# Other start addresses for the stationary and moving operands of a float32r block pair

## The edit

The two low panels get one piece of memory with two views. `wlo_f` starts 64 bytes before a multiple of 256 bytes (counted from the first tensor), and the feature panels outside the first stage use it; `wlo` starts 64 bytes later, on the multiple, and all other panels use it. A panel is written through the view that its matmuls read. `xT` and `whi` stay on multiples of 256 bytes. Eight words of `act_gap` put `act` 32 bytes past the multiple, and `MOE_SHIFT` does the same for the tiles of the expert jobs (`xg`, `hT`, and what lies among them); the moving chunks of these stages stay on it. `brow`, `sti` and `st` move into or before the gaps, `vT` becomes `vcol`, shorter, and the tensors behind it move up. The work, its order and its waits are as before.

```diff
@@ -31,6 +31,9 @@
 BANK = 512
+LOW_SHIFT = 16
+LOW_STEP = PANEL + 64
+MOE_SHIFT = 8
 ds = bass.ds
...
@@ -132,6 +135,9 @@
+        def here():
+            return -(-nc.sbuf_base // 32) * 32
+
         def sem(name):
...
@@ -139,17 +145,27 @@
         MR = 2 * KT * P + 2 * D + 2 * P + 2 * P + 2 * 2 * ET * P
-        moe_r = nc.alloc_sbuf_tensor_at("moe_r", [P, MR], F32R, offset=arena_at)
-        moe_f = nc.alloc_sbuf_tensor_at("moe_f", [P, BIG - MR], F32, offset=arena_at + 4 * MR)
+        moe_r = nc.alloc_sbuf_tensor_at("moe_r", [P, MR], F32R, offset=arena_at + 4 * MOE_SHIFT)
+        moe_f = nc.alloc_sbuf_tensor_at("moe_f", [P, BIG - MR - MOE_SHIFT], F32, offset=arena_at + 4 * (MR + MOE_SHIFT))
         raw = sb("raw", [P, RING, PANEL])
         whi = sb("whi", [P, 2, PANEL], F32R)
-        wlo = sb("wlo", [P, 2, PANEL], F32R)
+        st = sb("st", [P, 112])
+        low_at = here()
+        sb("low_memory", [P, LOW_STEP + PANEL + LOW_SHIFT], F32R)
+        wlo_f = nc.alloc_sbuf_tensor_at("wlo_f", [P, 2, LOW_STEP], F32R, offset=low_at)
+        wlo = nc.alloc_sbuf_tensor_at("wlo", [P, 2, LOW_STEP], F32R, offset=low_at + 4 * LOW_SHIFT)
+        brow = nc.alloc_sbuf_tensor_at("brow", [P, GROUPS + EXPERTS], F32, offset=low_at + 4 * (PANEL + LOW_SHIFT))
+        sti = nc.alloc_sbuf_tensor_at("sti", [P, 6], I32, offset=low_at + 4 * (PANEL + LOW_SHIFT + 24))
+        xT_at = here()
+        assert (low_at - arena_at) % 256 == 192 and (xT_at - arena_at) % 256 == 0
         xT = sb("xT", [P, KT * 2 * TM], F32R)
         h = sb("h", [P, TOK, D])
+        tmp_at = here()
         tmp = sb("tmp", [P, TOK, D])
         gB = sb("gB", [P, D])
+        sb("act_gap", [P, 8])
         act = sb("act", [P, 2, 2, T], F32R)
-        vT = sb("vT", [P, 6, P])
+        vcol = sb("vcol", [P, 5 * P + 3 * CT + KT])
         ident = sb("ident", [P, P])
...
@@ -159,18 +175,15 @@
         wk = sb("wk", [P, 7 * T])
-        st = sb("st", [P, 104])
-        sti = sb("sti", [P, 6], I32)
-        brow = sb("brow", [P, GROUPS + EXPERTS])
         ps = ctx.enter_context(nc.psum_tensor("ps", [P, 8, BANK], F32))
...
         xT5 = xT[:, 0:KT * BANK].rearrange("p (k c) -> p k c", k=KT)
-        more_raw = nc.alloc_sbuf_tensor_at("more_raw", [P, SLOTS - RING, PANEL], F32, offset=arena_at + 4 * (BIG + (RING + 2 + 2) * PANEL))
-        third = nc.alloc_sbuf_tensor_at("third", [P, 2, PANEL], F32R, offset=arena_at + 4 * (BIG + (SLOTS + 2 + 2) * PANEL))
+        more_raw = nc.alloc_sbuf_tensor_at("more_raw", [P, SLOTS - RING, PANEL], F32, offset=xT_at)
+        third = nc.alloc_sbuf_tensor_at("third", [P, 2, PANEL], F32R, offset=xT_at + 4 * (SLOTS - RING) * PANEL)
         row_scr = xT[:, (SLOTS - RING) * PANEL:(SLOTS - RING) * PANEL + TOK * D]
-        pair = nc.alloc_sbuf_tensor_at("pair", [P, 2, CT, T], F32R, offset=arena_at + 4 * (BIG + (RING + 4) * PANEL + KT * 2 * TM + TOK * D))
+        pair = nc.alloc_sbuf_tensor_at("pair", [P, 2, CT, T], F32R, offset=tmp_at)
         uext = big[:, 0:KT * EXT].rearrange("p (k c) -> p k c", k=KT)
...
@@ -191,10 +204,10 @@
         xg = moe_r[:, 0:2 * KT * P].rearrange("p (o k c) -> p o k c", o=2, k=KT)
-        moe_o = nc.alloc_sbuf_tensor_at("moe_o", [P, 2 * D], F32, offset=arena_at + 4 * 2 * KT * P)
+        moe_o = nc.alloc_sbuf_tensor_at("moe_o", [P, 2 * D], F32, offset=arena_at + 4 * (2 * KT * P + MOE_SHIFT))
         orow, gF = moe_o[:, 0:D], moe_o[:, D:2 * D]
-        tH = nc.alloc_sbuf_tensor_at("tok_h", [P, TOK * D], F32R, offset=arena_at + 4 * 2 * KT * P)[:, :].rearrange("p (t d) -> p t d", t=TOK)
-        tL = nc.alloc_sbuf_tensor_at("tok_l", [P, TOK * D], F32R, offset=arena_at + 4 * (BIG + (RING + 4) * PANEL + KT * 2 * TM + TOK * D))[:, :].rearrange("p (t d) -> p t d", t=TOK)
+        tH = nc.alloc_sbuf_tensor_at("tok_h", [P, TOK * D], F32R, offset=arena_at + 4 * (2 * KT * P + MOE_SHIFT))[:, :].rearrange("p (t d) -> p t d", t=TOK)
+        tL = nc.alloc_sbuf_tensor_at("tok_l", [P, TOK * D], F32R, offset=tmp_at)[:, :].rearrange("p (t d) -> p t d", t=TOK)
         h_rows = nc.dram_tensor("h_rows", [T, D], F32, kind="Internal").ap()
...
@@ -284,7 +296,7 @@
-            return wlo[:, s % 3, :] if s % 3 < 2 else third[:, 1, :]
+            return wlo[:, s % 3, 0:PANEL] if s % 3 < 2 else third[:, 1, :]
...
@@ -712,7 +724,7 @@
                 pool.wait_ge(hi_ready, n + s + 1)
-                pool.tensor_tensor(wlo[:, s, :], raw[:, s, :], whi[:, s, :], ALU.subtract).then_inc(lo_pool, 1)
+                pool.tensor_tensor(wlo_f[:, s, 0:PANEL], raw[:, s, :], whi[:, s, :], ALU.subtract).then_inc(lo_pool, 1)
...
@@ -1438,10 +1450,10 @@
-            def lo(n, s):
+            def lo(n, s, low=wlo_f):
                 v.wait_ge(hi_ready, n + (s + 1))
-                V.tensor_tensor(wlo[:, s % 2, :], raw[:, s % RING, :], whi[:, s % 2, :], ALU.subtract).then_inc(lo_ready, 1)
+                V.tensor_tensor(low[:, s % 2, 0:PANEL], raw[:, s % RING, :], whi[:, s % 2, :], ALU.subtract).then_inc(lo_ready, 1)
...
@@ -1671,7 +1683,7 @@
             split_act(xs[:, 1, :], 1, S_B + 2)
-            lo(B, 1)
+            lo(B, 1, wlo)
             for s in (2, 3):
...
@@ -1810,14 +1822,14 @@
-            def c_group(g, first=False):
+            def c_group(g, first=False, last=False):
                 for s in range(4):
...
                     if not (first and s < 2):
-                        lo(g * 4 + C, s + 2)
+                        lo(g * 4 + C, s + 2, wlo if last and s >= 2 else wlo_f)
                     if s % 2:
...
@@ -1830,7 +1842,7 @@
                 split_act(tiles[:, s, :], s, S_D + s + 1)
-            c_group(FT // 2 - 1)
+            c_group(FT // 2 - 1, last=True)
...
@@ -1850,14 +1862,14 @@
             def first_low_half():
-                lo(ZV, 0)
+                lo(ZV, 0, wlo)
                 chunk_updates(2)
...
-            turn(2, V_MIX2, 4, {3: first_low_half, 7: lambda: lo(ZV, 1)})
+            turn(2, V_MIX2, 4, {3: first_low_half, 7: lambda: lo(ZV, 1, wlo)})
             for q in range(8):
-                lo(ZV, q + 2)
+                lo(ZV, q + 2, wlo if q < 6 else wlo_f)
                 if q == 1:
...
@@ -2768,7 +2780,7 @@
                     at = k * width + part * P
-                    i = mm(ps[:, bank, 0:T], wlo[:, s % 2, at:at + P], high(k0 + k),
+                    i = mm(ps[:, bank, 0:T], wlo_f[:, s % 2, at:at + P], high(k0 + k),
                            start=False, stop=(k == count - 1))
...
@@ -2814,7 +2826,7 @@
                 for k in range(KT):
-                    i = mm(ps[:, 4 + s, 0:T], wlo[:, s, k * P:(k + 1) * P], xT5[:, k, 0:T], start=False, stop=(k == KT - 1))
+                    i = mm(ps[:, 4 + s, 0:T], wlo_f[:, s, k * P:(k + 1) * P], xT5[:, k, 0:T], start=False, stop=(k == KT - 1))
                 i.then_inc(mm_done, 1)
...
```

More of the change, by code:

```diff
@@ L219, in build_program @@
         V_FG2 = V_CW2 + 3 * CT
-        vcol = vT[:, :, :].rearrange("p r c -> p (r c)")
         diag = tmp[:, 0, 0:PE_LAST * P].rearrange("p (k c) -> p k c", c=P)
@@ L601, in panel_lo @@
                 pool.wait_ge(hi_ready, g * 4 + (s + 1))
-                pool.tensor_tensor(wlo[:, s % 2, :], raw[:, s, :], whi[:, s % 2, :], ALU.subtract).then_inc(lo_pool, 1)
+                pool.tensor_tensor(wlo[:, s % 2, 0:PANEL], raw[:, s, :], whi[:, s % 2, :], ALU.subtract).then_inc(lo_pool, 1)
             def pair_of(p):
@@ L1504, in _ @@
             v.wait_ge(vec_turned, 1)
-            V.tensor_copy(vT[:, 0, :], ps[:, 5, 0:P]).then_inc(vec_ready, 1)
+            V.tensor_copy(vcol[:, 0:P], ps[:, 5, 0:P]).then_inc(vec_ready, 1)
             v.wait_ge(scale_ready, 3)
@@ L1523, in _ @@
             v.wait_ge(vec_turned, 2)
-            V.tensor_copy(flat(vT[:, 1:5, :])[:, 0:TAPS * KT], ps[:, 2, 0:TAPS * KT])
-            V.tensor_copy(vT[:, 5, 0:3 * CT + KT], ps[:, 3, 0:3 * CT + KT]).then_inc(vec_ready, 1)
+            V.tensor_copy(vcol[:, V_DW:V_DW + TAPS * KT], ps[:, 2, 0:TAPS * KT])
+            V.tensor_copy(vcol[:, V_CW2:V_CW2 + 3 * CT + KT], ps[:, 3, 0:3 * CT + KT]).then_inc(vec_ready, 1)
             v.sem_inc(glu_done, 2)
@@ L1684, in b_group @@
                     if first and s == 0:
-                        lo(B, 2)
+                        lo(B, 2, wlo)
                     if not last:
@@ L1690, in b_group @@
                     elif not (first and s == 0 or last and s >= 2):
-                        lo(j + B, s + 2)
+                        lo(j + B, s + 2, wlo)
                     if not last:
@@ L1842, in group @@
                             else:
-                                lo(j + n0, s + 2)
+                                lo(j + n0, s + 2, wlo)
                 with v.Fori(0, (count - 4) // 4) as r:
@@ L1993, in _, with up_group @@
             v.wait_ge(gate_ready, 2 * KT + 2)
-            def up_group(r):
+            def up_group(r, last=False):
                 for s in range(4):
@@ L2006, in up_group @@
```

(8 more changed lines are left out.)

## The computation

```python
def swiglu(h, w_gate, w_up, w_down):
    return (jax.nn.silu(h @ w_gate) * (h @ w_up)) @ w_down
...
def first_block(...):
    ...
    for i in range(DEPTH):
        ...
        u = rms_norm(h, norm_mix_pre[i])
        u = conformer_conv(u, ...)           # w_in, gate, 31-tap depthwise convolution, layer norm, silu, w_out
        h = h + rms_norm(u, norm_mix_post[i])
        u = swiglu(rms_norm(h, norm_ffn_pre[i]), ffn_w_gate[i], ffn_w_up[i], ffn_w_down[i])
        h = h + rms_norm(u, norm_ffn_post[i])
    return h[:, N_META:]
...
def hierarchical_moe(x, w_rg, b_rg, w_re, b_re, w_gate, w_up, w_down):
    ...
    hid = jax.nn.silu(jnp.einsum('td,edf->tef', t, w_gate)) * jnp.einsum('td,edf->tef', t, w_up)
    y = jnp.einsum('tef,efd->td', hid * gate[:, :, None], w_down)
...
def second_block(x, ...):
    ...
    for l in range(DEPTH):
        xn = rms_norm_2(h, norm_mix_g[l])
        proj = xn @ w_in[l]
        ...
        y_conv = short_conv_mixer(b_c, c_c, h_c, conv_w[l]) @ w_up_conv[l]
        y_sgu = spatial_gating_mixer(z_s, ...) @ w_up_sgu[l]
        g_conv, g_sgu = jnp.split(jax.nn.sigmoid(gate_logits), 2, axis=-1)
        h = h + (g_conv * y_conv + g_sgu * y_sgu) @ w_out[l]
        h = h + hierarchical_moe(rms_norm_2(h, norm_ffn_g[l]), ...)
    return rms_norm_2(h, norm_final_g)
```

## Baseline

| what | value |
|---|---|
| median of 2 runs | 2221.36 us (2221.27 to 2221.46) |
| span of the profiled execution | 2219.5 us |
| mean granted clock | 0.998 |
| TensorE busy | 2201.7 us, 99%, 11916 matmuls |
| weight loads (PEld) busy | 1904.6 us, 86% |
| VectorE busy | 1618.5 us, 73% |
| ScalarE busy | 1212.5 us, 55% |
| feature panels, high: L2766, 128 x 512 | 2528 + 128 matmuls |
| feature panels, low: L2771, 128 x 256 | 2528 + 128 matmuls |
| row panels: L2644 and L2657, 128 x 512 | 1072 + 536 + 96 + 48 matmuls |
| expert jobs: L2999, L3004 and L3016, 128 x 512 | 672 + 352, 336 + 176, 344 + 192 + 172 matmuls, and smaller groups |
| all waits of TensorE for another engine | under 2 us at any one line |

### One profiled run, no edit

The page is one execution under the profiler, slowest core; times in us unless marked ns, Lnnn a source line. Parts: engine busy times, 40 slices in busy tenths (PEclk is TensorE's granted clock), DMA queues, the critical chain, the costliest instruction groups (busy, mean ns, idle before and its releaser), DMA issues.

```text
span 2219.5 us, 34337 instructions
## 1 busy us (share of the span) xinstructions
PE 2201.7 (99%) x11916; PEld 1904.6 (86%) x11916; DVE 1618.5 (73%) x1962; ACT 1212.5 (55%) x1249; POOL 245.4 (11%) x121
## 2 busy tenths in 40 slices
PE   9999999999999999999999999999999999999998
PEld 9999778888888888888888888888888888888886
DVE  6999886555555554445696665567569899999998
ACT  5456564444444443344553454444467778787886
POOL 5999000000000000000000010000020000101001
PEclk9999999999999999999999999999999999999999
DMA  8655448666666655555677676665559999999995
GB/s 232 195 170 173 171 152 227 189 189 189 189 189 188 188 183 197 189 190 191 188 201 197 171 194 188 188 186 189 190 210 367 380 359 376 382 372 392 369 378 239
DMA packets 446407, 516.41 MB, mean 233 GB/s; under 512 B 13003, under 2 KB 407923, under 8 KB 410355
## 3 DMA queue, kind: packets, MB, share of 16 engines
q1 hardware_dynamic: 443268, 502.21, 69.5%
q0 software_dynamic: 2800, 13.13, 1.5%
q10 hardware_dynamic: 272, 0.20, 0.0%
HBM read 514.45 MB, written 6.29 MB: 235 GB/s over the span
## 4 chain that ended last, share of the span: by engine, by line
PE 90%; DVE 5%; issue 2%; ACT 1%; DVEq 1%; POOL 0%; ACTq 0%; POOLq 0%
PE ps L2766 27%; PE ps L2644 16%; PE ps L2771 14%; PE ps L2999 10%; PE ps L3016 7%; PE ps L3004 5%; DVE ps L1567 3%; PE ps L2846 2%; PE ps L2657 1%; PE ps L2540 1%; PE ps L2445 1%; PE ps L2520 1%; PE ps L2521 1%; PE ps L2701 1%; DVEq L48 0%
## 5 line engine op out<-in xcount | busy, mean ns | idle before, releaser
L1444 DVE TENSOR_TENSOR wlo<-raw,whi 128x2048 fp32r<-128x2048 f32 x247 | 565.3, 2289 | 165.2 <-ACT whi L795 164.8
L795 ACT ACTIVATE whi<-raw 128x2048 fp32r<-128x2048 f32 x284 | 543.3, 1913 | 243.2 <-PE ps L2644 183.5
L2766 PE MATMUL ps<-xT,whi 128*128 128x512 f32 x2528 | 604.8, 391 | 0.1
L2766 PEld LDWEIGHTS ps<-xT,whi 128*128 128x128 f32 x2528 | 464.1, 188 | 89.8 <-issue 0.3
L2771 PEld LDWEIGHTS ps<-xT,wlo 128*128 128x128 f32 x2528 | 325.1, 191 | 13.5 <-DVE wlo L1444 0.6
L1105 ACT ACTIVATE wk<-ps 128x256 f32<-128x256 f32 x184 | 68.8, 383 | 479.6 <-PE ps L2771 479.4
L2771 PE MATMUL ps<-xT,wlo 128*128 128x256 f32 x2528 | 329.3, 283 | 0.2 <-DVE wlo L1444 0.2
L2644 PE MATMUL ps<-whi,act 128*128 128x512 f32 x1072 | 254.0, 389 | 0.0
L2644 PEld LDWEIGHTS ps<-whi,act 128*128 128x128 f32 x1072 | 201.1, 188 | 42.0 <-issue 0.3
L1458 DVE TENSOR_TENSOR wlo<-raw,whi 128x2048 fp32r<-128x2048 f32 x94 | 214.0, 2287 | 4.6 <-ACT whi L803 4.3
L1805 DVE TENSOR_TENSOR wk<-ps,wk 128x256 f32<-128x256 f32 x184 | 77.9, 423 | 154.5 <-ACT wk L1105 152.9
(11 more groups left out here) (410 smaller groups left out, 2681.0 us busy)
## 6 DMA issues: line engine op xcount, KB each, us to landing
raw<-in_w_in SPq DMA_DIRECT2D x72, 1024.0 KB, 5.5
raw<-in_w_exp_up SPq DMA_DIRECT2D x56, 1024.0 KB, 7.2
raw<-in_ffn_w_gate SPq DMA_DIRECT2D x44, 1024.0 KB, 5.6
raw<-in_ffn_w_up SPq DMA_DIRECT2D x44, 1024.0 KB, 5.6
raw<-in_ffn_w_down SPq DMA_DIRECT2D x44, 1024.0 KB, 4.7
raw<-in_w_exp_gate SPq DMA_DIRECT2D x40, 1024.0 KB, 6.5
raw<-in_conv_w_in SPq DMA_DIRECT2D x32, 1024.0 KB, 6.2
more_raw<-in_w_exp_down SPq DMA_DIRECT2D x32, 1024.0 KB, 7.8
```

Source lines behind the costliest of these rows:

```text
L795: fn(whi[:, s % 2, :], raw[:, s % RING, :], ACT.Copy).then_inc(hi_ready, 1)
L1444: V.tensor_tensor(wlo[:, s % 2, :], raw[:, s % RING, :], whi[:, s % 2, :], ALU.subtract).then_inc(lo_ready, 1)
L2766: mm(out_at, whi[:, s % 2, at:at + P], moving, start=(k == 0), stop=False)
```

## Timing with the edit

Slower: a run takes 1.1% more time than it did.

| what | before | after |
|---|---|---|
| median | 2221.36 us | 2245.09 us (2244.69 to 2245.49) |
| span of the profiled execution | 2219.5 us | 2243.7 us |
| mean granted clock | 0.998 | 0.999 |
| TensorE busy | 2201.7 us, 99% | 2226.3 us, 99% |

The kernel became slower by 1.1%: ratio 1.0108, 95% interval 1.0091 to 1.0124. All of it shows as TensorE busy time, 24.6 us more, over the same 11916 matmuls. The lines of the kernel after stand 12 further down (L2766 is L2778, L2771 is L2783, L2644 is L2656, L3016 is L3028, L2520 is L2532, L2540 is L2552, L2846 is L2858).

The account below looks back on a forecast made before the run. The tensor engine was taken to set the end, through the pace of its matmuls. A gain of 3 ns on about 6,750 matmuls, 20 us, took 2221 us to a forecast of 2202 us, range 2172 to 2224.

Parts of the forecast that it names:

- what bounds the kernel: Whole kernel: the tensor engine sets the end, matmul lines make most of the chain; time changes only through matmul pace.
- which matmuls: The change separates tile and chunk starts for 2,656 low feature and about 4,090 row and expert matmuls, not high feature ones.
- the sign for the row and expert matmuls: Row and expert stages: about 4,090 matmuls at 226.7 ns each were to get faster, by 3 ns each.
- the evidence for it: First stage: chunks 0, 64, 128 or 192 bytes off still pay 10 to 12 ns; an offset is worth 1.5 to 3.
- the gain of the low feature matmuls: Feature panels outside the first stage: 2,656 low matmuls at 119.4 ns were to gain 3 ns each.
- The way to the other side: Moved matmuls: distances of 64 and 32 bytes meet a worse phase, 3 ns more each, 2241 us; slower by over 2% 0.03.

## Looking back

### Why the prediction was wrong

**The main cause.** The change slowed the kernel from 2221.36 to 2245.09 us because it put 32 bytes between the start of the stationary tile and that of the moving chunk, modulo 256 bytes, in the row and expert stages. Their 512-column matmuls went from 226.7 to 233.3 ns in the chain, with no wait added and the clock at 1.00 in both. Added up from start to start, the row matmuls took 11.1 us more and the expert ones 12.1 us more, 23.2 us, where the time rose by 23.7. With the row and expert tiles alone moved the kernel took 2244.57 us, and with the low panels alone moved 2222.13. With tile and chunk both moved by 32 bytes the pace was 226.7 ns again and the time 2222.12 us: it is the distance between the two that costs, not the tile's place. Why a distance costs is not shown.

**Right: what bounds the kernel.** The prediction said that TensorE sets the end and that time can change only through the pace of its matmuls. That held: TensorE's time without work is 17.8 us before and 17.4 after, and all 24 us are in the paces.

**Right: which matmuls.** About 4,090 row and expert matmuls and 2,656 low feature ones were named as those whose distance changes. The first set did slow and the second did gain.

**Wrong: the sign for the row and expert matmuls.** The prediction took the 13.3 ns that each pays above its 512 columns for a toll of the two reads starting at the same place, part of which any distance would take away. Four distances were measured, 32, 64 and 128 bytes on and 32 back. All gave 233.3 ns in the chain; 256 bytes gave the 226.7 ns of no distance. So the 3 ns that each was to gain, 12 of the forecast's 20 us, came as a loss of 6.6 ns. A tile and a chunk that start at the same place modulo 256 bytes were the fastest state seen for 512 columns, not the colliding one. What remains above the columns, 13.3 ns there and 20 ns at the other distances, does not vanish at any distance tried.

**Wrong: the evidence for it.** The step rested on the first stage, whose chunks start 0, 64, 128 or 192 bytes off the tiles and which pays 10 to 12 ns above its columns. But its matmuls have 272 columns. They stand nearer to the low feature matmuls of 256, where a distance of 64 bytes is in fact the better state by 1.7 ns (119.6 to 117.9), and did not settle the matter for 512. A difference of 1.5 to 3 ns between matmuls of unlike length was carried over to all lengths. Whether it is the length that turns the sign is not shown: low feature panels and row panels differ in more than that.

**Mis-sized: the gain of the low feature matmuls.** Forecast at 3 ns each, it was 1.7 ns, 28 ns a panel of 16. The sign was right, but by a reasoning that gave the wrong sign on the 512-column matmuls, so it does not bear that reasoning out.

**Missed: what the neighbour pays.** The prediction left the high feature matmuls out of the sum, since their operands stay where they were. But a high panel that follows a low panel moved by 64 bytes takes ten matmuls to settle at 226.7 ns instead of five and lasts 3690 ns for 3655. This 35 ns eats the 28 ns of the low half; so with the low panels alone moved the ratio was 1.0005 (0.9995 to 1.0014). With the low panels put back the high ones settled after five again.

**The way to the other side.** The prediction also named a loss: the new distances meet a worse phase, at 3 ns on every matmul moved, 2241 us. That is the way it went, at more than twice the price and on the row and expert matmuls alone; that the total came close to 2241 is the luck of two errors that offset each other. It was given too little weight, and the range ended at 2224.

### What to carry to other kernels

Where 128 x 128 float32r tiles alternate with 512-column chunks, start the tile and the chunk at the same place modulo 256 bytes: in this kernel every other distance tried (32, 64 and 128 bytes on, 32 back) cost 6.7 ns on 226.7, 3%, of each matmul. Judge an address by matmuls of the same length and the same kind of panel, and count the panels that follow as well as the one that was moved, since a stretch can hand its loss to the next. When a pace is in question, two distances can go into two stages of one run, each read from its own part of the chain.

### What the runs showed of the hardware

- With tile and chunk starting at the same place modulo 256 bytes (in step), 512 columns take 226.7 ns, 544 cycles of 2.4 GHz at a granted clock of 1.00; out of step 233.3 ns, 560 cycles, whether the distance is 32, 64 or 128 bytes or 32 the other way. The mean does not change with the distance, only the pattern of single steps (231 to 235 ns at 32 bytes, 230 to 237 at 64, 229 and 238 at 128). Why the price is the same for all is not known; no run here looks into the memory.
- For the 256 columns of the low feature panels it is the other way round: 119.6 ns in step, 117.9 with the tile 64 bytes before the chunk (no other distance was tried).
- The state carries over: a high panel with the same addresses settles in five or ten matmuls, 3655 or 3690 ns for its 16, by what ran ahead of it.
- The Trainium skill, page "TensorE: Matmul & The Clock Gate", section "Wait — 56ns, not 53.3ns?", gives for back-to-back matmuls on a warm array a step of N / 2.4 GHz plus about 2.5 ns, 215.7 ns at N = 512. The float32r matmuls of this kernel, each with a weight load of its own, do not come down to that in any run here: 226.7 ns was the lowest steady pace.
